# Grouped attention's value product in plain fp32, and the hand-over from the dilated stage rearranged

**Trace summary.** One profiled execution on the slowest core, in us unless ns is written; L12 is line 12 of the kernel. 1 busy time (PEld: TensorE's weight loads), 2 busy tenths in 40 slices (PEclk: granted clock), 3 DMA queues, 4 the chain that ended last, 5 costly groups with the idle time before them and its releaser, 6 DMA issues. The chain is left out here.

```text
span 1645.1 us, 24428 instructions
## 1 busy us (share of the span) xinstructions
PE 1479.8 (90%) x7966; PEld 1191.1 (72%) x7966; DVE 1181.8 (72%) x1933; ACT 874.5 (53%) x1314; POOL 268.0 (16%) x321
## 2 busy tenths in 40 slices
PE   7899999959995999997999539999999999999964
PEld 2677777748885787786888437888888888888731
DVE  3875756637773888796443558889989988998848
ACT  2412121135562877785222118878887888788721
POOL 1311101100010345432000011111111111110043
PEclk9899999969997999998999759999999999999987
DMA  9654454382676312211224457999999999999675
GB/s 355 240 161 145 145 193 148 116 261 31 115 184 138 151 59 91 60 53 62 91 101 149 182 206 240 406 405 405 404 400 408 405 403 401 407 405 400 254 254 218
DMA packets 177733, 380.57 MB, mean 231 GB/s; under 512 B 34047, under 2 KB 86639, under 8 KB 177653
## 3 DMA queue, kind: packets, MB, share of 16 engines
q1 hardware_dynamic: 164932, 333.90, 57.4%
q0 software_dynamic: 7680, 27.28, 4.5%
q10 hardware_dynamic: 5040, 18.35, 2.8%
HBM read 320.26 MB, written 59.23 MB: 231 GB/s over the span
## 5 line engine op out<-in xcount | busy, mean ns | idle before, releaser
L2203 DVE TENSOR_TENSOR exp_w_lo<-ahead_raw,exp_w_hi 128x1024 fp32r<-128x1024 f32 x376 | 438.0, 1220 | 52.4 <-ACT exp_w_hi L2139 48.1
L2139 ACT CAST exp_w_hi<-ahead_raw 128x1024 fp32r<-128x1024 f32 x376 | 367.8, 1049 | 51.9 <-PEq L1771 29.4
L685 PE MATMUL prj_pp<-prj_w_hi,prj_hT_hi 128*128 128x512 f32 (+1 forms) x400 | 151.9, 380 | 8.2 <-DVE prj_w_lo L207 7.6
L685 PE MATMUL prj_pp<-prj_w_lo,prj_hT_hi 128*128 128x512 f32 (+1 forms) x400 | 148.5, 371 | 0.0
L685 PE MATMUL prj_pp<-prj_w_hi,prj_hT_lo 128*128 128x512 f32 (+1 forms) x400 | 148.1, 370 | 0.0
L1332 DVE CUSTOM_DVE_ANT_0 gqa_s<-gqa_sc,gqa_zero 128x1024 f32<-128x1024 f32 (+1 forms) x80 | 83.8, 1059 | 43.9 <-PE gqa_sc L1440 37.5
L2281 PE MATMUL exp_pa<-exp_w_hi,exp_xT_hi 128*128 128x512 f32 x256 | 104.5, 408 | 5.0 <-DVE exp_xT_lo L2207 5.0
L2100 POOL COPY exp_rows<-route_tokens 128x1 int32 (+1 forms) x30 | 34.2, 1140 | 444.2 <-PE exp_txp L2265 444.2
L2281 PE MATMUL exp_pb<-exp_w_hi,exp_xT_hi 128*128 128x512 f32 x256 | 102.1, 399 | 3.8 <-DVE exp_w_lo L2203 3.8
L2281 PE MATMUL exp_pa<-exp_w_hi,exp_xT_lo 128*128 128x512 f32 x256 | 102.1, 399 | 0.0
L2281 PE MATMUL exp_pb<-exp_w_lo,exp_xT_hi 128*128 128x512 f32 x256 | 101.9, 398 | 0.0
(11 more groups left out here) (329 smaller groups left out, 3324.2 us busy)
## 6 DMA issues: line engine op xcount, KB each, us to landing
ahead_raw<-in_w SPq DMA_DIRECT2D x376, 512.0 KB, 5.9
prj_ring<-in_w_ada SPq DMA_DIRECT2D x32, 512.0 KB, 5.0
y<-exp_y ACTq DMA_DIRECT2D x32, 512.0 KB, 7.2
prj_ring<-in_w_adaf SPq DMA_DIRECT2D x16, 512.0 KB, 5.1
y<-ahead_raw SPq DMA_DIRECT2D x5, 1536.0 KB, 12.5
plain_w_lo<-in_w_in SPq DMA_DIRECT2D x7, 1024.0 KB, 13.8
plain_w_hi<-in_w_ada SPq DMA_DIRECT2D x6, 1024.0 KB, 14.7
prj_x<-in_x_all SPq DMA_DIRECT2D x10, 512.0 KB, 4.3
```

What stands on the lines that cost most here:

```text
L685: mm = pe.matmul(pp[PLACE_OF[t, n] % 4][:, 0:hi - lo], a[:, b, k, :], w[:, k, lo:hi], start=(k == 0 and w is w_hi and a is hT_hi), stop=(k ...
L2139: act.copy(w_hi[:, to, :], src).then_inc(hi_done, 1)
L2203: dve.tensor_tensor(w_lo[:, to, :], raw_at(e, c)[0], w_hi[:, to, :].bitcast(F32), ALU.subtract).then_inc(lo_done, 1)
```

**Timings so far.**

| what | us |
|---|---|
| time, median of 3 (lowest, highest) | 1647.61 (1641.76, 1649.37) |
| the profiled execution: its time, its span | 1646.85, 1645.1 |
| PE, DVE, ACT busy over the span | 1479.8, 1181.8, 874.5 |
| stretch 540 to 580 us (grouped): PE, DVE, ACT busy of 40 | 39.53, 35.70, 32.68 |
| stretch 660 to 700 us (grouped): PE, DVE, ACT busy of 40 | 36.06, 30.53, 29.16 |
| last issue of the dilated stage's stores; first grouped matmul | 516.32; 529.17 |
| idle of PE ahead of that first matmul | 16.7 |
| grouped probabilities, high part (ACT cast), low part (DVE subtraction), one of 128x512 | 0.587, 0.684 |
| idle of the grouped transposes for the low part before | 6.7 |

**Computes.**

```python
def block(qblk):                                   # mixer_axial_gqa, 128 queries at a time
    s = jnp.einsum('bqkgd,bskd->bkgqs', qblk, k, preferred_element_type=F32) * scale
    p = jax.nn.softmax(s, axis=-1).astype(v.dtype)
    return jnp.einsum('bkgqs,bskd->bqkgd', p, v, preferred_element_type=F32).astype(q.dtype)
...
o = jnp.concatenate([rmsnorm(o_a, on_a_g), rmsnorm(o_b, on_b_g)], axis=-1)   # o_a: dilated branches joined
...
def run(args):                                     # one expert on its 128 slots
    xblk, e = args
    a = jnp.dot(xblk, w1[e])
    b = jnp.dot(xblk, w3[e])
    return jnp.dot(jax.nn.silu(a) * b, w2[e])
```

**Patch.**

- The six stores of zeros are issued during the first three head pairs (heads 0 to 5) and no longer one in the fourth.
- The end of the dilated stage no longer waits for the branches' stores; SP waits for them in the grouped stage ahead of the first load of branches. The staging buffer `ob` lives on through that stage.
- The values of the grouped stage are loaded as fp32 into their own tile and not split. The transposed probabilities are not split either: ACT takes one PSUM tile of a step out, DVE the other, both as plain copies.
- The value product is fp32. Chunks of 128 keys go in pairs, the even one into output partitions 0 to 63, the odd one into 64 to 127, two pairs every second step.
- In the experts' first iteration, the split of the first tokens stands behind chunk 0 and no longer behind chunk 3.

```diff
@@ stage_dilated
-                    if 1 <= h < NHA - 1:
+                    if h < NHA - 2:
...
-                        first, end = NE + (h - 1) * NOV // (NHA - 2), NE + h * NOV // (NHA - 2)
+                        first, end = NE + h * NOV // (NHA - 2), NE + (h + 1) * NOV // (NHA - 2)
...
-            for b in range(4):
-                sp.wait_ge(stored[b], 64 * (NHA // 4))
             sp.wait_ge(zeros_stored, 16 * (NHA - 2))
+            sp.wait_ge(vb_loaded, 16)
...
@@ stage_grouped
             load_q(1)
+            load_q(2)
+            for b in range(4):
+                sp.wait_ge(branches_stored[b], 64 * (NHA // 4))
             load_branches(0)
-            load_q(2)
...
-            def keep_hi(n):
+            def keep_pT(n):
                 u, hh = STEPS[n]
-                for half in range(2):
-                    act.wait_ge(tp_ready[half], n + 1)
-                    if hh in (0, None) and u >= 2 and half == 0:
-
-                        act.wait_ge(pv_ready, u - 1)
-                    act.copy(*halves(p_hi, u, hh, half)).then_inc(hi_kept[half], 1)
+                act.wait_ge(tp_ready[0], n + 1)
+                if hh in (0, None) and u >= 2:
+
+                    act.wait_ge(pv_ready, u - 1)
+                act.copy(*halves(u, hh, 0)).then_inc(pT_kept[0], 1)
...
-            def keep_lo(n):
+            def keep_pT(n):
                 u, hh = STEPS[n]
-                for half in range(2):
-                    dve.wait_ge(hi_kept[half], n + 1)
-                    lo, src = halves(p_lo, u, hh, half)
-                    hi, _ = halves(p_hi, u, hh, half)
-                    dve.tensor_tensor(lo, src, hi.bitcast(F32), ALU.subtract).then_inc(lo_kept[half], 1)
+                dve.wait_ge(tp_ready[1], n + 1)
+                if hh in (0, None) and u >= 2:
+
+                    dve.wait_ge(pv_ready, u - 1)
+                dve.tensor_copy(*halves(u, hh, 1)).then_inc(pT_kept[1], 1)
...
-                lo, hi = part * n_ch // of, (part + 1) * n_ch // of
-                for c in range(lo, hi):
-                    for p in (p_hi, p_lo):
-                        mm = pe.matmul(ot[:], v2[:, c0 + c, kv].rearrange("p a d -> p (a d)"),
-                                       p[:, u % 2, c].rearrange("p h t -> p (h t)"),
-                                       start=(c == 0 and p is p_hi), stop=(c == n_ch - 1 and p is p_lo))
+                pairs = n_ch // 2
+                for c in range(2 * (part * pairs // of), 2 * ((part + 1) * pairs // of), 2):
+                    for odd in range(2):
+                        mm = pe.matmul(ot[odd * HD:(odd + 1) * HD, :], v[:, c0 + c + odd, kv, :], pT[:, u % 2, c + odd].rearrange("p h t -> p (h t)"),
+                                       start=(c == 0), stop=(c == n_ch - 2))
...
-                    else:
-                        values(u - 1, hh, G)
+                    elif hh % 2:
+                        values(u - 1, hh // 2, 2)
@@ stage_experts (scalar and vector)
-                    if first(e) and c == 3:
+                    if first(e) and c == 0:
                         split_xT(0, 0)
```

More of the change, by code:

```diff
@@ L721, in load_o, with stage_dilated @@
             sp.dma_start(self.raw[:, KC + t, :], o_dram[t * P:(t + 1) * P, :]).then_inc(self.o_loaded[t], 16)
-def stage_dilated(nc, retired, ahead, kT_b, kL_b, v2_b, parts_b, qT_b, ident_f, ident, fold, q_dram, k_dram, v_dram, count_tab, branches, y_dram):
+def stage_dilated(nc, retired, ahead, kT_b, kL_b, v_b, parts_b, qT_b, ob, stored, ident_f, ident, fold, q_dram, k_dram, v_dram, count_tab, branches, y_dram):
     near_dram, far_dram = branches
@@ L745, in stage_dilated @@
         s, pT = m.sb("s", [P, 4, 2, WIN]), m.sb("pT", [P, 4, 4, P])
-        ob = m.sb("ob", [P, 4, STEPS, 2, BW])
         warm = m.sb("warm", [P, 1])
@@ L753, in stage_dilated @@
                  "qb_loaded", "b_hi", "b_lo", "turned", "turn_kept", "scores_ready", "masked",
-                 "exped", "tp_ready", "pT_kept", "pv_ready", "o_kept")
+                 "exped", "tp_ready", "pT_kept", "pv_ready", "o_kept", "vb_loaded")
         (id_made, id_ready, zeros_made, pads_made, zeros_stored, counts_loaded, v_loaded, kv_loaded, qb_loaded,
-         b_hi, b_lo, turned, turn_kept, scores_ready, masked, exped, tp_ready, pT_kept, pv_ready, o_kept
+         b_hi, b_lo, turned, turn_kept, scores_ready, masked, exped, tp_ready, pT_kept, pv_ready, o_kept, vb_loaded
          ) = (m.sem(n) for n in names)
-        q_loaded, k_loaded, stored = m.sems("q_loaded", HP), m.sems("k_loaded", HP), m.sems("stored", 4)
+        q_loaded, k_loaded = m.sems("q_loaded", HP), m.sems("k_loaded", HP)
         block = m.block()
@@ L813, in _ @@
                     sp.dma_start(k[:, :, 0:P], k_dram[:, WA:WA + P].rearrange("(t p) n -> p t n", p=P)).then_inc(kv_loaded, 16)
-                    sp.dma_start(q[:, :, 0:P], v_dram[:, VA:VA + P].rearrange("(t p) n -> p t n", p=P)).then_inc(kv_loaded, 16)
+                    sp.dma_start(v_b[:].rearrange("p t k d -> p t (k d)"), v_dram[:, VA:VA + P].rearrange("(t p) n -> p t n", p=P)
+                                 ).then_inc(vb_loaded, 16)
                     sp.wait_ge(turned, NGR * 4)
@@ L829, in _ @@
                 for h in (2 * p, 2 * p + 1):
-                    if 1 <= h < NHA - 1:
-                        if h == 1:
+                    if h < NHA - 2:
+                        if h == 0:
                             sp.wait_ge(zeros_made, 1)
-                        first, end = NE + (h - 1) * NOV // (NHA - 2), NE + h * NOV // (NHA - 2)
+                        first, end = NE + h * NOV // (NHA - 2), NE + (h + 1) * NOV // (NHA - 2)
                         sp.dma_start(y_dram[first * P:end * P, :].rearrange("(p b) (r d) -> p (b r) d", p=P, d=WIN),
                                      zeros[:].unsqueeze(1).to_broadcast([P, (end - first) * D // WIN, WIN])).then_inc(zeros_stored, 16)
-            for b in range(4):
-                sp.wait_ge(stored[b], 64 * (NHA // 4))
             sp.wait_ge(zeros_stored, 16 * (NHA - 2))
+            sp.wait_ge(vb_loaded, 16)
         @block.gpsimd
@@ L855, in _ @@
                                        parts_b[:, :, 0, :].rearrange("p (t a) d -> p t a d", a=2).bitcast(F32), ALU.subtract).then_inc(b_lo, 1)
[L856 to L860, removed]
         @block.scalar
@@ L864, in split_hi_b @@
             def split_hi_b(kv):
-                act.wait_ge(kv_loaded, 32)
+                act.wait_ge(kv_loaded, 16)
                 for c in range(2):
@@ L871, in split_hi_b @@
                     act.copy(parts_b[:, :, 0, :].rearrange("p (t a) d -> p t a d", a=2), q[:, 0:4, P:2 * P].rearrange("p t (a d) -> p t a d", d=HD)).then_inc(b_hi, 1)
[L872 to L875, removed]
             def keep_turned(hp, i):
@@ L1090, in _, with stage_grouped @@
                 values(*step)
-def stage_grouped(nc, retired, ahead, w_out, on_a_g, on_b_g, x_all, kT, kL, v2, parts0, qT0, ident_f, ident, fold, q_dram, branches, o_dram):
+def stage_grouped(nc, retired, ahead, w_out, on_a_g, on_b_g, x_all, kT, kL, v, parts0, qT0, branches_stored, ident_f, ident, fold, q_dram, branches, o_dram):
     near_dram, far_dram = branches
@@ L1124, in stage_grouped @@
         s, prob = m.sb("s", [P, 2, S0]), m.sb("prob", [P, 2, S0])
-        p_hi, p_lo = m.sb("p_hi", [P, 2, NT0, G, P], F32R), m.sb("p_lo", [P, 2, NT0, G, P], F32R)
+        pT = m.sb("pT", [P, 2, NT0, G, P])
         oT = m.sb("oT", [P, 2, G, P])
@@ L1140, in stage_grouped @@
          o_ready, gapped, weighted, summed, rsum_ready, merged, lowest) = (m.sem(n) for n in names)
-        tp_ready, hi_kept, lo_kept = m.sems("tp_ready", 2), m.sems("hi_kept", 2), m.sems("lo_kept", 2)
+        tp_ready, pT_kept = m.sems("tp_ready", 2), m.sems("pT_kept", 2)
         q_loaded, stored, joined, parts_loaded = (m.sems("q_loaded", 2), m.sems("stored", 2), m.sems("joined", 2),
@@ L1156, in shared_at, with halves @@
             return [(kind, u) for at, kind, u in SHARED if at == n]
-        def halves(dst, u, hh, half):
+        def halves(u, hh, half):
             c = NT0 // 2
             if hh is not None:
-                return dst[:, u % 2, half * c:(half + 1) * c, hh, :], tp[half][:].rearrange("p (c t) -> p c t", t=P)
-            return (dst[:, u % 2, 0:2, 2 * half:2 * half + 2, :], tp[half][:].rearrange("p (h c t) -> p c h t", h=2, t=P))
+                return pT[:, u % 2, half * c:(half + 1) * c, hh, :], tp[half][:].rearrange("p (c t) -> p c t", t=P)
+            return (pT[:, u % 2, 0:2, 2 * half:2 * half + 2, :], tp[half][:].rearrange("p (h c t) -> p c h t", h=2, t=P))
         @block.sync
@@ L1311, in _ @@
                     exp(n + 1)
-                keep_hi(n)
+                keep_pT(n)
                 keep_q(n)
@@ L1403, in _ @@
                     mask(n + 2)
-                keep_lo(n)
+                keep_pT(n)
                 for kind, w in shared_at(n):
@@ L1452, in p_transposes @@
                     if n:
```

(19 more changed lines are left out.)

**Effect.** The edit saved 1.2% of the run time.

| what | before | after |
|---|---|---|
| time, median of 3, us (lowest, highest) | 1647.61 (1641.76, 1649.37) | 1626.39 (1624.32, 1627.43) |
| ratio to before, 95% interval | | 0.988 (0.9857 to 0.9903) |
| span of the profiled execution, us | 1645.1 | 1625.7 |
| PE busy; DVE busy; ACT busy, us | 1479.8; 1181.8; 874.5 | 1479.8; 1140.7; 842.1 |

A forecast was written before the change was run, and what follows sets the result against it. The prediction took TensorE to bound the grouped stage. From 1647.6 us it subtracted 8 for the hand-over, 5 for the shorter chain of copies and 3 for the experts' start, giving about 1632 us, range 1616 to 1652.

The forecast's parts named there:

- TensorE bounds the grouped stage: Grouped stage: TensorE busy 39.53 of 40 us in a full stretch, while VectorE and ScalarE have some slack.
- The gap shrinks by 12 us: Ahead of the grouped stage: TensorE's 16.7 us gap loses two transfer waits, first grouped matmul about 12 us earlier.
- 4 us of it come back as a stall for the first branches, net gain 8: Early grouped stage: VectorE needs branches loadable only after their stores land; 4 us given back, net gain 8.
- The fp32 value product costs TensorE nothing, because its column halves run side by side: Grouped stage's value product: fp32 pair 0.86 us against 0.94 for four fp32r; no TensorE change, within 5 us over 68 pairs.
- the other side: Value product: column halves do not overlap, 68 pairs cost 53 us more, about 1684 us; chance of slower 0.16.
- 5 us from the shorter chain of copies: Grouped stage, between transposes: one copy replaces cast and subtraction, removing most of 6.7 us idle time; gain 5 us.
- 3 us at the start of the experts: Experts' start: TensorE's 5.0 us wait for the first tokens' low part shortens with three chunks fewer ahead; gain 3 us.

**Why the prediction was right, and in which step it missed.**

The main cause of the gain is the hand-over between the dilated and the grouped stage: the zeros are stored earlier, and the wait for the stores of branches has moved into the grouped stage, so that the dilated stage ends without waiting for transfers. With it alone put back the kernel took 1642.2 us against 1626.4, by ratios to the kernel before 14.0 us (about 10 to 18) of the 19.8 us gained; the traces show 13.0 us of it as idle time of TensorE ahead of the first grouped product, 17.12 against 4.16 us.

- **"TensorE bounds the grouped stage."** Right, and it is what makes the rest readable. In the changed kernel TensorE is busy for 222.1 of the 238.8 us of that stage. VectorE's busy time fell by 41.1 us and ScalarE's by 32.4 us, TensorE's stayed at 1479.8 us, and the value path (values and probabilities unsplit, the product in plain fp32) put alone into the kernel before gained 0.26% (0.14 to 0.39), 4.3 us. The other way round, when all value products were moved into one column half, each group of four took 1.71 us more on TensorE, 58 us over 34 groups, and the stage grew by 59.7.
- **The gap shrinks by 12 us.** Right: 16.71 us became 4.16, 12.6 less. Of the two waits at the end of the dilated stage, for the stores of zeros and for those of branches, the zeros weighed more: with only the zeros put back the idle time was 16.15 us and the kernel took 1641.1 us; with only the branch wait put back it was 12.04 us and 1635.6 us.
- **4 us of it come back as a stall for the first branches, net gain 8.** This is the term that was mis-sized. The stall is there, 2.55 us on VectorE, but TensorE lost only 1.52 us to it, as it had scores and transposes to make in the meantime; and the whole hand-over was worth 14.0 us by the timed kernels, not 8. Idle time less stall, 12.6 - 1.5, is 11 us; the other 3 us lie within what the ratios leave open. The clock explains little of them. Over the first 20 us of the grouped stage the granted clock averaged 0.92 in the changed kernel and 0.88 both in the kernel before and with the hand-over put back. With the two levels of 1.0 (2.4 GHz) and 0.5 (1.2 GHz) this is 3.2 us at the low level in place of 4.8, worth an estimated 0.8 us; and with only the branch wait put back, behind 12.04 us of idle time, it was 0.93, so the idle time alone doesn't decide it.
- **The fp32 value product costs TensorE nothing, because its column halves run side by side.** Right, and shown: 0.93 us for two chunks against 1.02 before. With all products moved into one half the group of four took 3.57 us in place of 1.86 and the kernel 1689.7 us. That is what the prediction named as the other side, at 1684 us; its 53 us were nearly the right price, 59.7 in the grouped stage and about 65 by the ratios. The step to the overlap was weaker than it read: I took it over from the row halves of the dilated scores. The Trainium skill, "TensorE: Matmul & The Clock Gate", Part 3, says that matmuls placed in different tiles of the array run concurrently, and that the tile's column comes from where the output starts in PSUM; the trace agrees, with a factor of 3.57 / 1.86 = 1.92 for two halves.
- **5 us from the shorter chain of copies.** About right in size: the value path alone gave 4.3 us, its interval 2.3 to 6.4. It is not all chain. The idle time ahead of the transposes fell from 6.7 to 2.3 us with the value path alone (3.7 in the changed kernel, where 1.52 are the stall for the first branches), while 1.8 us of waiting came up ahead of scores; and a pair of chunks takes 0.09 us less on TensorE. How the gain divides between chain and product was not measured.
- **3 us at the start of the experts.** Right in the trace: the idle time ahead of the first expert products fell from 5.0 to 2.4 us, and with the split put back behind chunk 3 it was again 6.9 us from the first token transpose to the first product, against 4.3. That kernel took 1631.6 us, with an interval that overlaps the changed kernel's, so the time itself doesn't show the gain.

The sum was 16 us and the measured gain is 21 us by medians, 19.8 by the ratio (16.0 to 23.6). The term that stands out of the sum is the hand-over, priced at 8 and worth 14.

**What to carry to other kernels.**

At the end of a stage look for the transfer that lands last, not for the wait that is longest in the profile: here SP waited 7.0 us for a branch store and then 4.4 us for the last zeros, which were issued last and are the largest transfer, yet the zeros alone held the stage nearly as long as both. A store that nobody reads soon (here zeros) belongs early, and a wait for a store belongs ahead of its reader. Remove all such waits together, since transfers land side by side and one of them alone still holds the stage: here 12.0 us of idle time with the zeros back, 7.9 with the branch wait back, 13.0 with both. And before an engine is relieved, read who bounds the stage: over 70 us of saved busy time on two engines came to about 4 us here, while splitting into fp32r parts and plain fp32 on two column halves cost TensorE nearly the same.

**What the runs showed of the hardware that was not expected.**

- Products on different column halves overlapped although they were not neighbours. With both even chunks issued first and then both odd ones, four products took 1.87 us, the same as in turn (1.86), and 3.57 us when all were in one half; in the first 0.4 us two records ran at once in both orders, and one with a single half. The Trainium skill, "TensorE: Matmul & The Clock Gate", Part 3, section "The mechanism", says that matmuls keep the order of the program in start and end. Here that would have put the odd chunks behind the even ones, about 3.0 us for the group by pitches of 0.43 us; the measured 1.87 us speaks against a strict order between halves, and the measurement decides.
- An fp32 product of 512 columns on the full array has a pitch of 0.86 us, an fp32r one about 0.235. The Trainium skill, "FP8 and Floating Point Precision", section "TensorE Precision Notes", names four passes through the array for true fp32; the trace nearly agrees, with a ratio of 3.7.
- On VectorE taking a plain copy of 128x512 out of PSUM costs as much as the subtraction did, 686 against 684 ns; on ScalarE the copy took 576 and the cast 587. What the unsplit path saves is the number of passes, 68 on each engine in place of 136, not the price of one.
- The same program in the grouped stage took 238.8 us in the changed kernel, 235.9 with only the experts' first split put back and 239.9 with only the zeros put back. Differences below 4 us in one stage are not to be read from single traces.
